# High products ahead of low ones at the front of each layer, a reordered first norm, and two later GpSimd splits in a hybrid flow-matching step

### Which function is being tuned?

```python
def rmsnorm(x, g):
    xf = x.astype(F32)
    y = xf * lax.rsqrt(jnp.mean(xf * xf, axis=-1, keepdims=True) + NORM_EPS)
    return (y * g.astype(F32)).astype(x.dtype)

def adaln(cond, w, b):
    m = (jax.nn.silu(cond) @ w + b)[:, None, :]
    return jnp.split(m, 3, axis=-1)

def modulate(x, g, shift, scale):
    return rmsnorm(x, g) * (1 + scale) + shift

for i in range(DEPTH):
    sh_s, sc_s, g_s = adaln(c, ada_w[i], ada_b[i])
    hs = modulate(xs, norm_g[i], sh_s, sc_s)
    ...                                   # mixer i % 3: h @ w_in first
    xs = xs + g_s * out_s
```

### What does the change do?

It has five parts. (1) The first projection tiles of a layer do, for block k, the two products with `h_hi` (`high_products`, waiting for `h_high`), then those of block k-1 with `h_lo` (`low_products`, waiting for `h_ready`). (2) In the first layer's norm TensorE sums blocks 0 to 5 directly and VectorE adds only blocks 6 and 7 to block 5; the spread is put ahead of the second modulation pair, and copies and adds of the pairs change places. (3) ScalarE reports the diagonal of each 128 tokens, and the spread waits for each. (4) The unread transposes ahead of the spread go from 18 to 6, those behind it from 40 to 12; before the last norm 18 become 6, and 6 are new in the first layer. (5) GpSimd waits for two low halves before a slab of the SSD layer and before the second half of a slab of the mLSTM layer.

```diff
+        def high_products(pe, b, hi, lo, k):
+            for c in HALVES_OF:
+                pe.matmul(wide(b)[:, c], hi[:, k], h_hi[:, k, c], start=(k == 0), stop=False)
+                pe.matmul(wide(b)[:, c], lo[:, k], h_hi[:, k, c], start=False, stop=False)
+
+        def low_products(pe, b, hi, k):
+            for c in HALVES_OF:
+                mm = pe.matmul(wide(b)[:, c], hi[:, k], h_lo[:, k, c], start=False, stop=(k == KD - 1))
+            return mm
...
             for tt in range(NT):
-                ins = act.activation(n_diag[:, tt * P:(tt + 1) * P], ident[:], ACT.Copy, scale=n_col[:, tt:tt + 1])
-            ins.then_inc(rooted, 1)
+                act.activation(n_diag[:, tt * P:(tt + 1) * P], ident[:], ACT.Copy, scale=n_col[:, tt:tt + 1]
+                               ).then_inc(rooted, 1)
...
+        SQ_ADDED = 5
...
         def norm_sum(pe, l, k):
-            if 0 < k < KD - 1:
+            first, last = (0, KD - 1) if l else (0, SQ_ADDED)
+            if l and k not in (first, last):
                 return
...
         def norm_spread(pe, l):
-            pe.wait_ge(rooted, 2 * l + 2)
             for tt in range(NT):
+                pe.wait_ge(rooted, (NT + 1) * l + 1 + tt + 1)
                 mm = pe.matmul(n_rstd[:, tt * P:(tt + 1) * P], ones[:], n_diag[:, tt * P:(tt + 1) * P], start=True, stop=True)
...
         def first_dve(dve):
-            norm_add(dve, 0, 1)
-            norm_add(dve, 0, 2)
             ada_pair_copy(dve, 0)
-            for k in range(3, KD - 1):
-                norm_add(dve, 0, k)
+            norm_add(dve, 0, SQ_ADDED + 1)
+            norm_add(dve, 0, SQ_ADDED + 2)
             ada_pair_add(dve, 0)
             norm_roots(dve, 0)
             norm_inverse(dve, 0)
-            ada_pair_copy(dve, 1)
             norm_scale(dve, 0, 0)
             norm_scale(dve, 0, 1)
-            ada_pair_add(dve, 1)
+            ada_pair_copy(dve, 1)
             norm_low(dve, 0, 0)
...
+            for j in range(1, ADA_PAIRS):
+                ada_pair_add(dve, j)
+                norm_scale(dve, 0, 2 * j)
+                norm_low(dve, 0, 2 * j - 1)
+                norm_scale(dve, 0, 2 * j + 1)
+                if j + 1 < ADA_PAIRS:
+                    ada_pair_copy(dve, j + 1)
+                norm_low(dve, 0, 2 * j)
+            norm_low(dve, 0, KD - 1)
...
                 ada_pair_pe(pe, 0)
+                norm_sum(pe, 0, 0)
+                norm_sum(pe, 0, 1)
                 ada_pair_pick(pe, 0)
-                norm_sum(pe, 0, 0)
-                norm_sum(pe, 0, KD - 1)
+                for n in range(2, SQ_ADDED + 1):
+                    norm_sum(pe, 0, n)
+                keep_busy(pe, 0, 6)
+                norm_spread(pe, 0)
                 ada_pair_pe(pe, 1)
-                norm_spread(pe, 0)
-                ada_pair_pick(pe, 1)
...
-            for k in range(KD):
-                pe.wait_ge(h_ready, KD * 1 + k + 1)
-                for n, (b, hi, lo) in enumerate(first):
-                    mm = split3_tile(pe, b, hi[:, k], lo[:, k], h_hi[:, k], h_lo[:, k], start=(k == 0), stop=(k == KD - 1))
...
+            for k in range(KD + 1):
+                if k < KD:
+                    pe.wait_ge(h_high, KD * 1 + k + 1)
+                    for b, hi, lo in first:
+                        high_products(pe, b, hi, lo, k)
+                if k:
+                    pe.wait_ge(h_ready, KD * 1 + k)
+                    for n, (b, hi, lo) in enumerate(first):
+                        mm = low_products(pe, b, hi, k - 1)
...
             pool_t.after(pool.memset(s_acc, 0.0))
+            pool.wait_ge(h_ready, KD + 2)
             split_slab(pool)
...
             ml_in_pool(pool)
-            split_slab(pool)
+            slot, _, full, _ = slabs.take(HALVES)
+            split_half(pool, slot, full, 0)
+            pool.wait_ge(h_ready, 2 * KD + 2)
+            split_half(pool, slot, full, 1)
...
-                    keep_busy(pe, 0, 18)
+                    keep_busy(pe, 0, 6)
                     meet(pe, "pe")
                     norm_spread(pe, l)
-                    keep_busy(pe, 0, 40)
+                    keep_busy(pe, 0, 12)
```

More of the change, by code:

```diff
@@ L254, in split3 @@
             return pe.matmul(dst, a_lo, b_hi, start=False, stop=stop)
+        HALVES_OF = (slice(0, TOK // 2), slice(TOK // 2, TOK))
+        def high_products(pe, b, hi, lo, k):
[6 more added lines that the diff above has]
+            return mm
         def split3_tile(pe, b, hi, lo, x_hi, x_lo, start, stop, used=False):
@@ L594, in norm_act, with adds_done @@
                     ins.then_inc(h_high, 1)
+        SQ_ADDED = 5
+        def adds_done(l):
+            return KD - 1 - SQ_ADDED + (KD - 2) * l
         def norm_sum(pe, l, k):
-            if 0 < k < KD - 1:
+            first, last = (0, KD - 1) if l else (0, SQ_ADDED)
+            if l and k not in (first, last):
                 return
-            if k == 0:
-                pe.wait_ge(added, (KD - 2) * (l + 1))
+            if k == (first if l else last):
+                pe.wait_ge(added, adds_done(l))
             else:
@@ L605, in norm_sum @@
                 mm = pe.matmul(n_sums[:, tt:tt + 1], n_sq(l)[:, k, tt * P:(tt + 1) * P], ones[:, 0:1],
-                               start=(k == 0 and tt == 0), stop=(k == KD - 1 and tt == NT - 1))
-            mm.then_inc(summed, 1)
+                               start=(k == first and tt == 0), stop=(k == last and tt == NT - 1))
+            if k == last:
+                mm.then_inc(summed, 1)
         def sums_done(l, more=0):
-            return 3 * l + 2 + more
+            return 2 * l + 1 + more
         def norm_add(dve, l, k):
             dve.wait_ge(squared, KD * l + k + 1)
-            if k > 1:
-                dve.wait_ge(added, (KD - 2) * l + k - 1)
-            dve.tensor_tensor(n_sq(l)[:, 0], n_sq(l)[:, 0], n_sq(l)[:, k], ALU.add).then_inc(added, 1)
+            to = 0 if l else SQ_ADDED
+            if k > to + 1:
+                dve.wait_ge(added, adds_done(l - 1) + k - 1 if l else k - SQ_ADDED - 1)
+            dve.tensor_tensor(n_sq(l)[:, to], n_sq(l)[:, to], n_sq(l)[:, k], ALU.add).then_inc(added, 1)
         def keep_busy(pe, b, n):
@@ L637, in norm_inverse @@
         def norm_inverse(dve, l):
-            dve.wait_ge(rooted, 2 * l + 1)
+            dve.wait_ge(rooted, (NT + 1) * l + 1)
             dve.reciprocal(n_col, n_col).then_inc(sums_read, 1)
@@ L988, in first_pe, with first_between_pe @@
                 ada_pair_pe(pe, 0)
+                norm_sum(pe, 0, 0)
+                norm_sum(pe, 0, 1)
                 ada_pair_pick(pe, 0)
-                norm_sum(pe, 0, 0)
-                norm_sum(pe, 0, KD - 1)
+                for n in range(2, SQ_ADDED + 1):
+                    norm_sum(pe, 0, n)
+                keep_busy(pe, 0, 6)
+                norm_spread(pe, 0)
                 ada_pair_pe(pe, 1)
-                norm_spread(pe, 0)
-                ada_pair_pick(pe, 1)
-            elif k in (2, 4):
+        def first_between_pe(pe, k):
+            if k in (2, 4):
                 ada_pair_pe(pe, k // 2 + 1)
-            elif k in (3, 5):
-                ada_pair_pick(pe, k // 2 + 1)
+            if k in (0, 3, 5):
+                ada_pair_pick(pe, (k + 1) // 2 if k else 1)
         def mla_in_pe(pe, r):
@@ L1014, in mla_in_pe @@
             at_once = AT_ONCE[r]
-            for k in range(KD):
+            for k in range(KD + 1):
                 if r == 0:
                     first_pe(pe, k)
[L1018 to L1022, removed]
+                if k < KD:
+                    pe.wait_ge(h_high, KD * 3 * r + k + 1)
+                    for n in range(at_once):
+                        hi, lo, split = place[n // 2]
+                        c = slice(n % 2 * P, (n % 2 + 1) * P)
+                        if n % 2 == 0 and k % 4 == 0:
+                            pe.wait_ge(w_split, split[k // 4])
+                        high_products(pe, big(n), hi[:, :, c], lo[:, :, c], k)
+                if r == 0:
+                    first_between_pe(pe, k)
+                if k:
+                    pe.wait_ge(h_ready, KD * 3 * r + k)
+                    for n in range(at_once):
+                        mm = low_products(pe, big(n), place[n // 2][0][:, :, n % 2 * P:(n % 2 + 1) * P], k - 1)
+                        if k == KD:
+                            mm.then_inc(S["lat_done"], 1)
             for n in range(at_once, IN_TILES):
@@ L1654, in ssd_in_pe @@
             first = [(big(2), wd_hi, wd_lo), (big(0),) + tile_weights("B", 0)[0:2], (big(1),) + tile_weights("C", 0)[0:2]]
-            for k in range(KD):
-                pe.wait_ge(h_ready, KD * 1 + k + 1)
-                for n, (b, hi, lo) in enumerate(first):
-                    mm = split3_tile(pe, b, hi[:, k], lo[:, k], h_hi[:, k], h_lo[:, k], start=(k == 0), stop=(k == KD - 1))
-                    if k == KD - 1:
-                        mm.then_inc(S["s_pj_done"] if n else S["s_pe_in"], 1)
```

(33 more changed lines are left out.)

### Where does the old version spend its time?

One profiled execution on the slowest core, in us unless ns is written; L12 is line 12 of the kernel. 1 busy time (PEld: TensorE's weight loads), 2 busy tenths in 40 slices (PEclk: granted clock), 3 DMA queues, 4 the chain that ended last, 5 costly groups with the idle time before them and its releaser, 6 DMA issues.

```text
span 2642.1 us, 39036 instructions
## 1 busy us (share of the span) xinstructions
PE 2506.8 (95%) x16457; PEld 2156.1 (82%) x16457; DVE 1191.2 (45%) x1886; ACT 866.8 (33%) x1700; POOL 1382.8 (52%) x794
## 2 busy tenths in 40 slices
PE   5989999989999998999999999999999999999988
PEld 4976666988999998898977987987887899966668
DVE  3245556256666667715312412413415313455553
ACT  3124444145445546203321321221222102244431
POOL 3434445536667667553645545545546454454452
PEclk8999999999999999998999999999999999999999
DMA  7342220326555553231211211212211332311101
GB/s 259 101 127 68 78 90 17 113 53 185 165 160 160 175 151 106 89 101 53 75 60 61 91 56 64 90 49 73 92 54 48 120 120 53 94 31 21 27 17 72
DMA packets 297024, 238.89 MB, mean 90 GB/s; under 512 B 61150, under 2 KB 280864, under 8 KB 295828
## 3 DMA queue, kind: packets, MB, share of 16 engines
q1 hardware_dynamic: 290784, 205.10, 26.2%
q10 hardware_dynamic: 2404, 21.22, 2.1%
q0 software_dynamic: 3664, 10.09, 1.1%
HBM read 212.28 MB, written 24.09 MB: 89 GB/s over the span
## 4 chain that ended last, share of the span: by engine, by line
PE 86%; DVE 8%; ACT 2%; POOL 1%; DMA 1%; issue 1%; ACTq 0%; SPq 0%; DVEq 0%; POOLq 0%
PE ps L259 12%; PE ps L263 12%; PE ps L262 12%; PE ps L252 4%; PE ps L254 4%; PE ps L253 4%; PE ps L1640 4%; PE ps L1644 4%; PE ps L1643 4%; PE ps L1221 4%; PE ps L1294 3%; PE ps L2757 3%; PE ps L1276 3%; PE ps L456 2%; PE ps L1165 2%; PE ps L1741 2%
## 5 line engine op out<-in xcount | busy, mean ns | idle before, releaser
L278 POOL TENSOR_TENSOR w_hi<-ring,ones 128x1024 fp32r<-128x1024 f32 x212 | 411.6, 1941 | 583.5 <-DMA ring<-in_mla_w_in_dram 121.5
L279 POOL TENSOR_TENSOR w_lo<-ring,w_hi 128x1024 fp32r<-128x1024 f32 x212 | 522.7, 2466 | 16.7
L259 PE MATMUL ps<-h_hi,w_hi 128*128 128x320 f32 x1248 | 401.0, 321 | 27.5 <-DVE h_lo L663 13.5
L263 PE MATMUL ps<-h_hi,w_lo 128*128 128x320 f32 x1248 | 390.1, 313 | 0.0
L262 PE MATMUL ps<-h_lo,w_hi 128*128 128x320 f32 x992 | 309.7, 312 | 0.0
L1439 POOL TENSOR_TENSOR room<-room 128x640 f32<-128x640 f32 (+1 forms) x148 | 164.7, 1149 | 239.8 <-DVE room L1379 239.8
L259 PEld LDWEIGHTS ps<-h_hi,w_hi 128*128 128x128 f32 x1248 | 238.5, 191 | 37.3 <-DVE h_lo L663 14.9
L262 PE MATMUL ps<-yT_r,w_hi 128*128 128x320 f32 x768 | 240.1, 313 | 0.0
L1640 PE MATMUL ps<-h_hi,w_hi 128*128 128x320 f32 x736 | 236.2, 321 | 3.0 <-DVE room L2042 3.0
L263 PEld LDWEIGHTS ps<-h_hi,w_lo 128*128 128x128 f32 x1248 | 238.5, 191 | 0.0
L1644 PE MATMUL ps<-h_hi,w_lo 128*128 128x320 f32 x736 | 228.3, 310 | 0.0
(11 more groups left out here) (413 smaller groups left out, 5490.1 us busy)
## 6 DMA issues: line engine op xcount, KB each, us to landing
yT<-in_ada_w_dram SPq DMA_DIRECT2D x28, 1024.0 KB, 7.7
ring<-in_ssd_w_in_dram SPq DMA_DIRECT2D x48, 512.0 KB, 6.4
ring<-in_ml_w_in_dram SPq DMA_DIRECT2D x48, 512.0 KB, 4.6
room<-acs_rows SPq DMA_DIRECT2D x80, 256.0 KB, 5.0
ring<-in_mla_w_in_dram SPq DMA_DIRECT2D x24, 512.0 KB, 4.8
hT<-in_ada_w_dram SPq DMA_DIRECT2D x12, 1024.0 KB, 5.1
room<-in_ada_w_dram SPq DMA_DIRECT2D x8, 1024.0 KB, 13.6
ring<-in_mla_w_out_dram SPq DMA_DIRECT2D x16, 512.0 KB, 3.9
```

The costliest lines, as they stand in the source:

```text
L259: mm = pe.matmul(wide(b)[:, c], hi, x_hi[:, c], start=start, stop=False)
L263: mm = pe.matmul(wide(b)[:, c], lo, x_hi[:, c], start=False, stop=stop)
L278: pool_t.after(pool.tensor_tensor(hi, raw, one.broadcast_to(raw.shape), ALU.mult))
L279: pool.tensor_tensor(lo, raw, hi.bitcast(F32), ALU.subtract).then_inc(w_split, 1)
```

### What were the times without the change?

| | before |
|---|---|
| median of 3 runs | 2647.91 us (2643.44 to 2651.39) |
| the profiled execution, its own time | 2643.79 us |
| its span in the trace | 2642.1 us |
| mean granted TensorE clock | 0.986 of full speed |
| TensorE matmul busy | 2506.8 us (95%) |
| GpSimd busy | 1382.8 us (52%) |
| VectorE busy | 1191.2 us (45%) |
| ScalarE busy | 866.8 us (33%) |
| chain that ended last | PE 86%, DVE 8%, ACT 2% |

### What was predicted before the run?

The prediction took TensorE, busy 95% of the span, to bound the kernel. Gains of 5.5 + 7 + 3 + 1 + 9 = 25 us, counted as 23, gave 2625 us, with a range of 2615 to 2637.

### Did it help?

The edit saved 0.5% of the run time.

The changed kernel took 2631.34 us (median of 6 runs, 2626.89 to 2642.41); the kernel before, beside it, 2646.3 us. The ratio is 0.995, with a 95% interval of 0.9933 to 0.9966: about 15 us faster. The profiled execution took 2626.89 us, its span 2625.2 us. One of the ten executions of the kernel that holds GpSimd for eight low halves was slow, 6260.75 us at a mean granted clock of 0.393; the median of the other nine is 2627.82 us, where 2628.01 us is the median of all ten.

A forecast was written before the change was run, and what follows sets the result against it.

The forecast's parts named there:

- TensorE's stalls for `h_lo`: Fronts of the layers: TensorE sat idle 16.7 and 2.7 us for `h_lo`, which an earlier start could win.
- The later split spares one further stall: SSD layer front: GpSimd's later split saves one more stall, within that layer's gain of about 5 to 6 us.
- The SSD layer: SSD layer front: 3.7 us from starting at `h_hi`, some 1.5 from the spread, one stall spared: about 5 to 6 us.
- such a gain should stay: All layers: time won ahead of the first products is kept, since weights and buffers follow TensorE; no separate size.
- The first layer: First layer: first product 7 us earlier, and high products fill part of three later stalls: about 9 us.
- The root was to come early: First layer's norm: four VectorE adds (3.60 us) leave the chain to the root at 37.14.
- a spread that no longer stands behind 18 unread transposes: SSD layer front: the spread, no longer behind 18 transposes, gives some 1.5 us more.
- a falling clock as the way to slower: Every front: fewer transposes lower TensorE's clock, doubling some 8 us of products at each of five; near 2665 us, chance 0.03.
- The mLSTM layer: mLSTM front, where the pair of `h_lo` operations took 4.76 us and the clock fell: about 7 us gained.
- the fourth: Fourth layer, whose split isn't held back: 3 us gained, since its low half still waits.
- the last norm: Last norm, after the layers: 1 us gained.

### Why was the prediction right in direction and too large in size?

The measured gain was 15 us (2646.3 to 2631.34 us, ratio 0.995, interval 0.9933 to 0.9966), of a forecast 23 us (its terms add up to 25.5 us, which it wrote as 25 and cut to 23). The range forecast, 2615 to 2637 us around 2625 us, held the measured time.

**The main cause is the order of the products.** Put alone into the kernel before, high products ahead of low ones took 2628.0 us against 2643.7 us beside it: 15.6 us, all of the gain. Taken out of the changed kernel, with the other four parts left in, it left 2645.9 us against 2646.5 us: nothing. With it alone TensorE's waits for the halves fell from 19.4 us to 3.0 us. In the change those for a low half fell to 0.7 us, with 8.3 us for a high half instead; without the new order they were 20.7 us. That TensorE's stalls for `h_lo` carry the gain was the right reading of the profile.

**"The later split spares one further stall" was wrong.** Held until two low halves are made, GpSimd's split struck blocks 2 and 3 of the SSD layer (4.17 and 3.86 us for pairs of operations that take 1.0 us undisturbed) instead of blocks 0 and 1. Without GpSimd's two waits the changed kernel took 2633.4 us (0.9938 to 0.9994 of before), not to be told from the change.

**The SSD layer: forecast 5 to 6 us, measured 2.1 us longer.** This is the term that failed most. TensorE's lead at its first product there grew from 8.3 to 13.0 us, near the forecast, and was 6.2 us at the layer's end. The step that failed is "such a gain should stay": this layer lasted 663.7 to 667.1 us in all eight traces, whatever its front did. Holding GpSimd for all eight low halves made VectorE begin the last of them 7 us earlier, counted from the layer's start, and made the layer 664.9 us long, against 664.8 before. Counted the same way, 3.5 of the 4.7 us won at the first product were left at the first convolution, and some 511 us into the layer the change was 2.4 us behind.

Two losses are seen in the change. TensorE waits 3.93 us for the first convolution (2.97 before), and the granted clock is 0.77 in the 15 us after 545; and in the last group one VectorE operation met GpSimd and took 2.63 us, after which TensorE waited 3.12 us (1.07 before). With the new order alone the first loss is the same (3.94 us, and 0.77), the second is missed (0.69 and 1.07 us), and the layer is the shortest of all, 663.7 us. Over the eight traces the two shortest layers are those with the wait of 1.07 us; the other six waited 2.55 to 3.42 us there. The meeting thus fits the loss, but no run changed it alone, and what holds the layer at its length is open.

**The first layer: forecast 9 us, 8.3 us in the trace, but not by the way forecast.** The root was to come early since VectorE adds less, and the first product 7 us earlier; then TensorE's own sums (8.26 us) ended last, the root came 2.6 us earlier and the first product 4.1 us. The tiles of the projection that follows were read 3.6 to 4.2 us earlier, not 9. Another 4.1 us came by 172 us, where a wait for the modulation fell from 4.1 to 1.3 us and GpSimd's split and VectorE no longer met; nothing in the forecast says so, and this was luck. With the new order alone and the old first norm the layer was as short, 512.95 against 513.15 us, so the new norm won nothing there. With the old first norm and the other changes the kernel took 2623.4 us, 23 us faster than before (ratio 0.9889 to 0.9922): by the medians of two separate groups of runs the new first norm costs some 8 us (23 against 15 us won), and the traces don't show where. That these 23 us are the figure forecast is luck too, since the forecast counted the new norm among the gains.

**Transposes.** The forecast gave some 1.5 us in the SSD layer to a spread that no longer stands behind 18 unread transposes, and named a falling clock as the way to slower. The lower clock is there: over its runs the change had a mean clock of 0.976 to 0.983, and with the old 18 and 40 transposes back 0.984 to 0.987. That kernel took 2628.05 us (0.9912 to 0.9957 of before), not to be told from the change. In the traces the fewer transposes made the mLSTM layer 3.0 us shorter, though 18 us of its front ran at a clock of 0.93 instead of 1.00, and the SSD layer 1.5 us longer; that clock and start cancel is argued, not shown. The mLSTM layer (7 forecast, 6.7 in the trace, of which the new order alone gave 3.7), the fourth (3, and 3.5) and the last norm (1, and 0.5) came out about as summed.

**What is left open.** The new order alone won 15.6 us and all parts but the new first norm 23 us; the intervals overlap (0.9914 to 0.9957, and 0.9889 to 0.9922), so whether the other parts add up to 7 us to the order is not shown. Undoing the transposes or GpSimd's waits one at a time moved the time by 3.3 us at most, and the spread that starts with each 128 tokens was never undone alone.

### What carries over to other kernels?

Where a product is split into parts whose operands come one after the other, issue what the first operand allows and let it cover the making of the second: this alone was worth 0.6% here, and holding another engine back was not a substitute, since it moved the stall to later blocks. When a stage starts earlier, look for what else may hold its length before counting the lead to the end, and try each part of a change alone: by the medians one of these five cost some 8 us, where all five together won 15.

### What did the runs show of the hardware?

A meeting of VectorE and GpSimd turns on tenths of a microsecond. The last group of the SSD layer in the kernel after, and then with the new order alone:

```profile
1003.43 2.38 POOL L2287 TENSOR_TENSOR room<-room,neg 128x1024 f32<-128x1024 f32 x1 [2.23 <-DMA room<-acs_rows]
...
1003.72 2.63 DVE L2145 TENSOR_TENSOR room<-room 128x512 f32<-128x512 f32 x1 [1.44 <-ACT room L1940]
...
1012.59 0.66 PE L1772 MATMUL ps<-room 128*64 128x128 f32 x8 [3.12 <-DVE yT L2160]
```

```profile
1003.44 0.69 DVE L2140 TENSOR_TENSOR room<-room 128x512 f32<-128x512 f32 x1 [1.44 <-ACT room L1935]
1003.82 2.55 POOL L2281 TENSOR_TENSOR room<-room,neg 128x1024 f32<-128x1024 f32 x1 [2.90 <-DMA room<-acs_rows]
...
1010.86 1.53 PE L1767 MATMUL ps<-room 128*64 128x128 f32 x24 [1.07 <-DVE yT L2155]
```

VectorE starting 0.29 us after GpSimd takes 2.63 us; starting 0.38 us before it, 0.69 us. The Trainium skill, "SBUF — State Buffer", section "SBUF: two separate sides", has the rule: a VectorE operation with two SBUF inputs and a GpSimd operation that reads SBUF share a port pair as an exclusive lock, and the one that starts second blocks for the other's whole instruction. The traces agree: the pair of low-half operations, both of whose tensors lie in SBUF, went from 1.0 to 4.17 us beside the split, while the scaling, which reads its second tensor from PSUM, stayed at 1.00 us at 525.15, with GpSimd's split starting at 525.37.

TensorE's clock shows in single rows of the kernel after:

```profile
549.96 0.64 PE L1666 MATMUL ps<-h_hi,w_hi 128*128 128x320 f32 x1 [3.93 <-DVE room L2073]
```

After this wait of 3.93 us the granted clock was 0.50 from 550 to 553 us, the lower level (1.2 GHz): the first matmul of 320 columns took 0.64 us, those that follow 0.47 us, against 0.31 us at the upper level (2.4 GHz).
